# Gate rows, convolution and output gate placed at the turns of attention units, on VectorE

**Profiler page.** One profiled execution on the slowest core, in us unless ns is written; L12 is line 12 of the kernel. 1 busy time (PEld: TensorE's weight loads), 2 busy tenths in 40 slices (PEclk: granted clock), 3 DMA queues, 4 the chain that ended last, 5 costly groups with the idle time before them and its releaser, 6 DMA issues. The chain is left out here.

```text
span 3333.5 us, 48516 instructions
## 1 busy us (share of the span) xinstructions
PE 3164.5 (95%) x19852; PEld 1901.0 (57%) x19852; DVE 1859.3 (56%) x3271; ACT 1305.3 (39%) x2351; POOL 83.2 (2%) x148
## 2 busy tenths in 40 slices
PE   6999989999999999999999998999999899999998
PEld 3576746756665556745755455454445556664444
DVE  5337666665544555767577466663333547863334
ACT  3234444444432334444444344343322236743322
POOL 0000001100000000001000000000000000000000
PEclk8999999999999999999999999999999998999999
DMA  7321111031122221111221332222222320023222
GB/s 301 127 78 39 39 43 39 20 100 43 40 92 73 82 90 65 39 56 48 65 80 61 114 127 77 76 89 101 101 90 101 125 75 1 2 79 111 101 91 86
DMA packets 48908, 264.17 MB, mean 79 GB/s; under 512 B 6024, under 2 KB 9736, under 8 KB 28080
## 3 DMA queue, kind: packets, MB, share of 16 engines
q1 hardware_dynamic: 48080, 260.69, 22.3%
q10 hardware_dynamic: 608, 0.38, 0.0%
HBM read 254.66 MB, written 4.19 MB: 78 GB/s over the span
## 5 line engine op out<-in xcount | busy, mean ns | idle before, releaser
L313 PE MATMUL banks<-h_sb,wsplit_sb 128*128 128x512 f16 (+2 forms) x8256 | 1577.7, 347 | 50.7 <-PEq L86 13.8
L313 PEld LDWEIGHTS banks<-h_sb,wsplit_sb 128*128 128x128 f16 x8256 | 798.3, 98 | 790.6 <-issue 115.0
L298 DVE SCALAR_TENSOR_TENSOR wsplit_sb<-ring_sb,wsplit_sb 128x1024 f16<-128x1024 f32 (+2 forms) x428 | 471.0, 1115 | 433.0 <-ACT wsplit_sb L288 430.4
L288 ACT ACTIVATE wsplit_sb<-ring_sb 128x1024 f16<-128x1024 f32 (+2 forms) x428 | 404.9, 961 | 619.8 <-PE banks L313 602.2
L313 PE MATMUL banks<-quads,wsplit_sb 128*128 128x512 f16 (+2 forms) x3300 | 589.8, 337 | 4.4 <-PEq L86 4.4
L313 PEld LDWEIGHTS banks<-quads,wsplit_sb 128*128 128x128 f16 x3300 | 321.6, 98 | 254.9 <-issue 10.6
L313 PE MATMUL banks<-wsplit_sb,h_sb 128*128 128x256 f16 x2112 | 240.0, 274 | 0.0
L313 PEld LDWEIGHTS banks<-wsplit_sb,h_sb 128*128 128x128 f16 x2112 | 206.9, 98 | 30.6 <-issue 5.3
L532 ACT ACTIVATE quads<-banks 128x256 f32<-128x256 f32 (+2 forms) x214 | 98.6, 463 | 299.4 <-PE banks L313 299.0
L619 PE MATMUL banks<-quads 64*128 64x256 f32 (+3 forms) x432 | 111.6, 502 | 19.6 <-DVE W_sb L1427 12.6
L1651 ACT ACTIVATE work_sb<-banks 128x768 f32<-128x768 f32 (+1 forms) x80 | 57.9, 724 | 172.0 <-PE banks L1662 131.4
(11 more groups left out here) (336 smaller groups left out, 3164.9 us busy)
## 6 DMA issues: line engine op xcount, KB each, us to landing
ring_sb<-in_w_in SPq DMA_DIRECT2D x52, 1024.0 KB, 4.8
ring_sb<-in_w_ffn SPq DMA_DIRECT2D x44, 1024.0 KB, 4.8
ring_sb<-in_w_merge SPq DMA_DIRECT2D x48, 768.0 KB, 4.4
ring_sb<-in_w_ffn SPq DMA_DIRECT2D x32, 704.0 KB, 4.0
quads<-in_w_mod SPq DMA_DIRECT2D x12, 1024.0 KB, 24.6
x_sb<-in_w_mod SPq DMA_DIRECT2D x12, 1024.0 KB, 7.4
ring_sb<-in_w_ab SPq DMA_DIRECT2D x12, 1024.0 KB, 5.2
ring_sb<-in_w_nsa SPq DMA_DIRECT2D x10, 1024.0 KB, 5.0
```

The source lines that it names most:

```text
L288: act.activation(m.wsplit[:, s, 0, half * n:half * n + n], m.ring[:, s, half * n:half * n + n], ACT.Copy, scale=WSCALE).then_inc(w.hi[s], 1)
L298: dve.scalar_tensor_tensor(m.wsplit[:, s, 1, half * n:half * n + n], m.ring[:, s, half * n:half * n + n], WSCALE, m.wsplit[:, s, 0, half * ...
L313: mm = pe.matmul(p.bank, *p.terms(k, pw, px), start=(p.opens and k == 0 and z == 0), stop=(p.closes and k == p.depth - 1 and z == 2))
```

**Old kernel.**

| what | value |
|---|---|
| time, median of 3 | 3331.78 us (3330.97 to 3334.57) |
| the profiled execution's own time | 3335.29 us |
| its span in the profile | 3333.5 us |
| TensorE matmuls | 3164.5 us busy, 95% |
| VectorE | 1859.3 us busy, 56% |
| ScalarE | 1305.3 us busy, 39% |
| differential attention, 214 to 412 us: TensorE / VectorE / ScalarE busy | 187.04 / 139.68 / 94.95 of 198 us |
| mLSTM, 440 to 680 us: the same | 226.30 / 157.98 / 100.33 of 240 us |

**Task.**

```
log_i, log_f = gate rows of a projection (4 heads x 2 directions x 768 tokens)
log_f = min(log_f, 0) - log(1 + exp(-|log_f|))        # log sigmoid
F = scan(+, log_f);  G = log_i - F;  M = scan(max, G) # forward and backward in time
column values: M and exp(-(F + M)), transposed so that tokens lie on partitions
q, k = silu(conv3(q, k))                               # depthwise, over time
weights = (q k^T) * exp(min(G - M, 0)), masked, normalized by max(|row sum|, exp(-(F+M)))
out = weights @ v, then gated: sigmoid(o) * silu(z)
```

**Modification.** Side work of VectorE no longer has nominal times of its own: `next_post` rounds a time up to the next unit's `post`, plus 0.05, so that the work is ordered right behind a unit's weights. The 14 gate-row steps are spread from the input's arrival to shortly before the column transposes, and the transposes wait for all 14 steps (13 before). Each convolution takes three turns of consecutive units (taps 1 and 0; tap 2; the product with the tanh), and the last one begins 30 instead of 16 nominal us before the end. Each output gate takes two turns.

```diff
+    def next_post(self, t):
+        return self.when("post", math.ceil((t - self.when("post", 0)) / self.period)) + 0.05
...
-        parts.append(Part(13, 96, 0, None, "act", column_store, before=(gsteps, 13), emit=gate_columns, cost=2.6))
+        parts.append(Part(13, 96, 0, None, "act", column_store, before=(gsteps, 14), emit=gate_columns, cost=2.6))
...
         g0 = gate_part.t1
+        gate_at = [a.next_post(g0 + 8.0 + (column_part.t0 - g0 - 16.0) * i / 13.0) for i in range(14)]
...
-            yield g0 + 16.0
+            yield gate_at[2] + 2.0
             act.wait_ge(gsteps, 3)
             act.activation(tmp, tmp, ACT.Exp).then_inc(soft, 1)
...
-            yield g0 + 8.0
+            yield gate_at[0]
             dve.wait_ge(rows_in, 64)
             step(dve.tensor_scalar(tmp, log_f, -1.0, None, ALU.mult))
...
-                yield g0 + 30.0 + 3.0 * i
+                yield gate_at[5 + i]
...
-            yield g0 + 54.0
+            yield gate_at[13]
             step(dve.tensor_scalar(log_f, log_f, -1.0, None, ALU.mult))
...
-            conv_at.append(max(last_part[i].t1 + 1.5, last_part[0].t1 + 1.5 + i * (d.end - last_part[0].t1 - 16.0) / (2 * KB - 1)))
+            conv_at.append(max(last_part[i].t1 + 1.5, last_part[0].t1 + 1.5 + i * (d.end - last_part[0].t1 - 30.0) / (2 * KB - 1)))
+        conv_turn = [[a.next_post(t) + a.period * n for n in range(3)] for t in conv_at]
...
-                yield conv_at[i]
+                yield conv_turn[i][0]
...
-                    yield conv_at[i] + 1.5 + e
+                    yield conv_turn[i][0] + 0.1 * (e + 1)
...
-                    yield conv_at[i] + 3.5 + e
+                    yield conv_turn[i][1] + 0.1 * e
...
-                yield conv_at[i] + 6.0
+                yield conv_turn[i][1] + 3.0
                 act.wait_ge(convolved, sum(2 + 2 * len(e) for e in edges[:i + 1]))
...
-                yield conv_at[i] + 8.0
+                yield conv_turn[i][2]
                 dve.wait_ge(tanh_done, i + 1)
...
+        out_at = [a.next_post(p.t1 + 2.0) for p in zparts]
...
-                yield p.t1 + 2.0
+                yield out_at[i]
                 dve.wait_ge(d.out[p.by], p.nth)
...
-                yield p.t1 + 5.0
+                yield out_at[i] + a.period
                 dve.wait_ge(tanh_done, i + 1)
...
-                yield p.t1 + 3.4
+                yield out_at[i] + 2.0
                 act.wait_ge(half_gated, i + 1)
```

More of the change, by code:

```diff
@@ L1262, in gate_act @@
             act.activation(gws[:, 0:KD * 16], gw, ACT.Copy, scale=WSCALE).then_inc(gate_hi, 1)
-            yield g0 + 16.0
+            yield gate_at[2] + 2.0
             act.wait_ge(gsteps, 3)
             act.activation(tmp, tmp, ACT.Exp).then_inc(soft, 1)
-            yield g0 + 20.0
+            yield gate_at[2] + 4.0
             act.wait_ge(soft, 1)
@@ L1277, in gate_dve @@
             dve.scalar_tensor_tensor(gws[:, KD * 16:], gw, WSCALE, gws[:, 0:KD * 16], ALU.mult, ALU.subtract).then_inc(gate_lo, 1)
-            yield g0 + 8.0
+            yield gate_at[0]
             dve.wait_ge(rows_in, 64)
             step(dve.tensor_scalar(tmp, log_f, -1.0, None, ALU.mult))
-            yield g0 + 11.0
+            yield gate_at[1]
             step(dve.tensor_tensor(tmp, tmp, log_f, ALU.min))
-            yield g0 + 14.0
+            yield gate_at[2]
             step(dve.tensor_scalar(log_f, log_f, 0.0, None, ALU.min))
-            yield g0 + 24.0
+            yield gate_at[3]
             dve.wait_ge(soft, 2)
             step(dve.tensor_tensor(log_f, log_f, tmp, ALU.subtract))
-            yield g0 + 27.0
+            yield gate_at[4]
             step(dve.memset(ones, 1.0))
             for i, (di, chunk) in enumerate(((0, slice(S, T)), (0, slice(0, S)), (1, slice(None, None, -1)))):
-                yield g0 + 30.0 + 3.0 * i
+                yield gate_at[5 + i]
                 first = F[:, 0, T - 1:T] if i == 1 else 0.0
@@ L1294, in gate_dve @@
                                             first, ALU.mult, ALU.add))
-            yield g0 + 39.0
+            yield gate_at[8]
             step(dve.tensor_tensor(G, log_i, F, ALU.subtract))
             for i, (di, chunk) in enumerate(((0, slice(S, T)), (0, slice(0, S)), (1, slice(None, None, -1)))):
-                yield g0 + 42.0 + 3.0 * i
+                yield gate_at[9 + i]
                 first = M[:, 0, T - 1:T] if i == 1 else 0.0
                 step(dve.tensor_tensor_scan(M[:, di, chunk], G[:, di, chunk], G[:, di, chunk], first, ALU.max, ALU.max))
-            yield g0 + 51.0
+            yield gate_at[12]
             step(dve.tensor_tensor(log_f, F, M, ALU.add))
-            yield g0 + 54.0
+            yield gate_at[13]
             step(dve.tensor_scalar(log_f, log_f, -1.0, None, ALU.mult))
```

**Effect.** New time over old: 1.0057, so slower.

The changed kernel takes 3352.18 us (median of 4 runs, 3346.41 to 3356.26) against 3331.94 us, 20.2 us more; the ratio, reckoned from all runs and not from the two medians, is 1.0057, 95% interval 1.0045 to 1.0069. So the change costs time, little but clear of noise. The profiled execution took 3352.16 us and its span is 3350.4 us. The profiled execution of the kernel before was 3.4 us above its median, so the two traces show 16.9 us of the 20.2. The page shows the same work: no engine is busier by more than 6 us, and TensorE's small rise is matmuls at a lower clock, not more of them.

A forecast was written before the change was run, and what follows sets the result against it. TensorE, 95% busy, was taken to bound the kernel. A gain of 8.5 us against 7 us of added wait gave -1.5 us, called -2 for a little more from transferred waits: 3330 us, range 3322 to 3338.

The forecast's parts named there:

- a gain of 8.5 us: Differential attention and mLSTM: shorter TensorE waits, 4.5 us in layer 0, 2 us in layer 1, about 2 us in mLSTM.
- a wait of 7 us: Before the column transposes: TensorE stands for the last gate step, 3.6 us in layer 0, the same taken for layer 1.
- 6.7 us seen in layer 0: Differential attention, layer 0: TensorE's waits for weights (2.6 and 1.5 us) and exponentials (2.6 us); part should go.
- the way to the other side: Side work behind every unit delays the next maximum, 0.3 us on 40 units, ending about 3342 us; slower 0.14.
- 2 us for two output-gate halves: mLSTM: TensorE's 6.2 us first wait for weights shortens as two 0.95 us halves move behind, worth about 2 us.

**Why the prediction was wrong.**

I forecast 3330 us, about the time of before; the changed kernel took 3352.18 us. The main cause of the 20 us is the gate rows' new turns: with them alone put back the kernel took 3335.33 us. Within them it is mostly the last of the fourteen steps. It was ordered behind the weights of the unit whose turn coincides with the column transposes, so TensorE stood 5.5 us (layer 0) and 4.6 us (layer 1) before the transposes and then ran at the lower clock. With that one step moved in the old kernel, nothing else, it took 3346.05 us against 3332.3, and differential attention grew, over both layers, by 11.0 of the 16.3 us that the whole change costs it. With the step one turn earlier in the changed kernel, these two stages were 5.0 us longer than before. That 11.0 and 5.0 make 16.0 of the 16.3 is in part luck: each is one execution, and the second edit crowds another turn.

The sum was a gain of 8.5 us against a wait of 7 us. Both steps failed, by about as much:

- **The gain of 8.5 us did not come.** I took 4.5 us in layer 0, 2 us in layer 1 and 2 us in mLSTM from waits seen near the side work; of 6.7 us seen in layer 0 I took off a third because the work would still stand ahead of the next row maximum. By the starts of the units (128 queries of one head each), layer 0 was 3.6 us ahead at unit 10 and only 0.9 us at unit 19; layer 1 was 1.4 us behind at unit 13. Behind the weights, the side work stands ahead of the next row maximum, then the exponentials are late and TensorE waits for those or for the next weights. I had named this as the way to the other side, at 0.3 us a unit, and still counted most of the gain. With the old gate rows and the new convolution and output gate, TensorE's waits in layer 0 were 5.1 us for weights and 5.4 for exponentials, against 7.3 and 4.0: nearly the same sum by other names. The reckoning left out a gap in the unit: between the row maximum and the weights VectorE waits for ScalarE's exponentials, 35.1 us in 18 units of layer 0 before and 48.5 us in 23 units after. The change moved side work out of it.
- **mLSTM.** I counted 2 us for two output-gate halves that move behind the weights. The first wait for weights there fell from 6.2 to 4.9 us, and layer 0 gained 1.4 us. Layer 1 lost 2.6 us: TensorE there waited 4.9 us for ScalarE's copies of the broadcast rows, which were 0.4 us before, while its wait for weights fell from 2.5 to 0.7 us. It is the output gate's doing: one such copy stood on ScalarE behind the gate's tanh, which waited 4.41 us for a half that VectorE now runs behind a unit's weights. The same waits of 4.9 and 4.41 us stand in the kernel with the old gate rows.
- **The wait at the transposes was foreseen, its price was not.** I read from the formula that the last step's turn coincides with the transposes, and put TensorE's stop at about 390.4 us; it was 391.3. But I priced it as the wait alone, 3.6 us a layer. The size of that wait was right for the old kernel: with the last step alone late there, TensorE stood 3.55 and 3.62 us, and yet the two stages grew by 11.0 us. In the changed kernel the stand of layer 0 was 5.5 us, as TensorE reached it 1.0 us earlier and, its unit's weights being late, the step ended 0.8 us later than reckoned. Behind it the transposes took 2.69 us instead of 1.64 and the next scores 2.94 instead of 1.57, at a granted clock of 0.59. By the starts of the units the place cost 9.6 us in layer 0 and 6.7 us in layer 1, 16.3 us where I had 7; 10.1 of these are the two stands. With 22 unread matmuls in the stand (matmuls whose results nobody uses) the transposes took 1.64 us again and the two stages were 5.3 us shorter: about a third of the price is the clock.
- **The sum.** Instead of -8.5 + 7, the traces give: the place of the transposes +16.3, the rest of differential attention about 0, mLSTM -1.4 and +2.6, all other stages -0.6, together 16.9 us.

What stays open: three ways of taking the stand out (the rows ready early, the last step one turn earlier, the transposes later) each gave only 3.6 to 7.4 us of time back, though 7.8 to 11.3 us of the two differential stages. Two reasons show in the traces: each edit crowds another turn or moves work ahead of a row maximum, and the stages that no edit touches took 2453.0 to 2459.8 us, the longest where the last step came one turn earlier. A layout with neither stand nor crowding was not tried, nor one that puts the side work into VectorE's gap.

**What to carry to other kernels.**

When side work is hung on the turns of a loop, ask twice: what stands right behind that turn on the same engine, and where the last piece's reader stands in the order of the engine that bounds. A step whose turn is rounded up to the place of its reader makes the bounding engine stand, however short the step is; here a step of 0.94 us did. Leave room between them, and count a stand of TensorE with the slower matmuls behind it. And before a wait is counted as a gain, find a place where the moved work stands ahead of nothing: here the new place stood ahead of the next row maximum, while the gap in which VectorE waits for the exponentials, about 2 us a unit, was left empty. That the gap would have held the work at no cost is not shown.

**What the runs showed of the hardware.**

The same wait can be followed by a lower clock or not. In a stage that the change doesn't touch, TensorE waits 2.82 us for VectorE in both kernels, after the same work. Before, then after the change, the 4 us behind that wait:

```profile
1193.80:1197.80 4.00, 3.99 (x21) 2.26 (x22) 4.00 (x6) 2.05 (x3) 0.00 (x0) 1.00 0.00 0
```

```profile
1200.80:1204.80 4.00, 3.98 (x11) 1.51 (x12) 4.00 (x6) 1.46 (x2) 0.00 (x0) 0.67 0.00 0
```

The granted clock is 1.00 in one and 0.67 in the other, 21 matmuls against 11. The Trainium skill, in "TensorE: Matmul & The Clock Gate", Part 1, states that the observation of TensorE's activity runs freely and does not start anew with the kernel. By that rule the wait's place in time could decide what follows it; these two rows agree with that, but no run here tests it.

What the clock costs a stage far from the change can be read off. The stretch between mLSTM of layer 0 and differential attention of layer 1 holds the same work in all eight traces. By the traces' clock records it took 577.0 us at a mean granted clock of 0.994 (before), 578.6 to 578.9 us at 0.991 (three kernels, the changed one among them), 580.0 us at 0.988 and 581.6 us at 0.985 (three kernels). So edits early in a kernel went with up to 4.7 us (0.1%) in a stage that they do not touch, about a quarter of the whole effect under study; why the clock fell more often in some of them is not shown.
